# A first layer whose opening RMS norm is applied behind its product instead of ahead of it

### Which function is being tuned?

```python
def rms_norm(x, g, eps=1e-6):
    y = xf * lax.rsqrt(jnp.mean(xf * xf, axis=-1, keepdims=True) + eps)
    return y * g

def conformer_conv(u, dw, dw_b, ln_g, ln_b):
    a, gate = jnp.split(u, 2, axis=-1)          # 768 values, 768 gates
    v = a * jax.nn.sigmoid(gate)
    v = causal_depthwise_conv_31(v, dw) + dw_b
    return jax.nn.silu(layer_norm(v, ln_g, ln_b))

# layer 0
h = rms_norm(x, norm_mix_g[0])
u = h @ a_w_in[0]                               # 1024 x 1792
conv_out = conformer_conv(u[..., :1536] + a_b_glu[0], ...)
qm = rms_norm(u[..., 1536:].reshape(B, S, 4, 64), mem_q_norm_g[0])
mix = concatenate([conv_out, memory_attention(qm, mk, mv)])
x = x + mix @ w_out[0]
# then an MLP, a second layer with sparse attention, and two further blocks
```

### What was edited?

The tiles of x go into the product with only the norm's per-channel weight applied: ScalarE writes `ah` as x times the weight when a tile has landed, and VectorE writes `al`, the rest. ScalarE also squares the tiles, VectorE adds the squares up in `rb`, and TensorE sums this one tile over the partitions, once for all tokens as a row and once by token, after the product `value0`. VectorE then multiplies each bank of gates and values by the reciprocal roots in `rb` and writes it to a scratch tile; the sigmoid and the gating read that. For the queries, which have tokens on the partitions, ScalarE's copy takes the reciprocal root `rt` as its scale. GpSimd's split of the second slab waits for the last `al`. The silu of `c`, used much later, moves from the start to the end of the stage.

```diff
@@ conformer_pe
-        self.squares_pe(e, "n0", 8, 512)
-        normed = lambda k: D.at("n0", k)
+        scaled = lambda k: D.at("n0", k)
...
         def value(p0):
-            self.lin(e, f"value{p0}", W, 0, 8, [128 * (p0 + n) for n in range(2)], self.xact, normed)
+            self.lin(e, f"value{p0}", W, 0, 8, [128 * (p0 + n) for n in range(2)], self.xact, scaled,
+                     after=None if p0 else lambda: [D.at("n0", 7)],
+                     between=None if p0 else self.roots_once(e, "n0", "xin", True))
@@ conformer_act
+        self.warm(a, ACT.Sqrt)
         a.f(self.identR, self.ident, ACT.Copy).then_inc(*C.up())
+        for k in range(8):
+            a.wait_ge(*self.x_in[k].at("x"))
+            a.f(self.ah[:, k, :], self.x[:, k, :], ACT.Copy, scale=self.p("norm_mix_g0", k)).then_inc(
+                *C.up("n0", "hi", k))
+        a.f(self.rb[:, :], self.x[:, 0, :], ACT.Square).then_inc(*C.up("xin", "xsq", 0))
+        for k in range(1, 8):
+            sq, free = self.sq.take("xin", "xsq", k)
+            a.wait_ge(*free)
+            a.f(sq[:, :], self.x[:, k, :], ACT.Square).then_inc(*C.up("xin", "xsq", k))
         a.wait_ge(*self.small_in["masks"].at("masks"))
         a.f(self.rounded[:, 128:512], self.macc[:, 0:384], ACT.Copy).then_inc(*C.up())
-        a.f(self.mc[:, :], self.p("c", 0, 8), ACT.Silu).then_inc(*C.up("mc"))
-        self.warm(a, ACT.Sqrt)
-        self.squares_act(a, "n0", self.xtile, 8, 512, lambda k: self.x_in[k].at("x"))
-        self.root_act(a, "n0", 512, 1024.0, "eps6", (None, 0))
-        self.high_act(a, "n0", 8, 512, self.hi_of, (None, 0))
+        self.roots_act(a, "n0", True)
+        self.warm(a, ACT.Sigmoid)
 
         def gate(p0):
             for n in range(2):
-                a.wait_ge(*P.at(f"gate{p0}", n))
+                s = self.scr.of("gate", p0 + n)
+                a.wait_ge(*D.at(f"gate{p0}", n))
                 if p0:
                     a.wait_ge(*D.at("vp", p0 - 2 + n))
-                a.f(self.sg[n][:, :], self.ps.of(f"gate{p0}", n)[:, :], ACT.Sigmoid,
-                    bias=self.p("a_b_glu", 6 + p0 + n)).then_inc(*self.ps.give(C, f"gate{p0}", n))
+                a.f(self.sg[n][:, :], s[:, :], ACT.Sigmoid, bias=self.p("a_b_glu", 6 + p0 + n)).then_inc(
+                    *self.scr.give(C, "gate", p0 + n))
...
-        self.root_act(a, "nmem", 256, 1024.0, "eps6", D.at("n0", "value", 7))
+        self.root_act(a, "nmem", 256, 1024.0, "eps6", D.at("vp", 5))
...
-            a.f(self.aq[:, t, :], self.ps.of("aq", t)[:, 0:256], ACT.Copy).then_inc(*self.ps.give(C, "aq", t))
+            a.wait_ge(*D.at("n0", "rt"))
+            a.f(self.aq[:, t, :], self.ps.of("aq", t)[:, 0:256], ACT.Copy, scale=self.rt[:, t:t + 1]).then_inc(*self.ps.give(C, "aq", t))
@@ conformer_dve
+        for k in range(8):
+            self.part_dve(d, "n0", k, lambda k: self.p("norm_mix_g0", k))
+        for k in range(8):
+            self.tile_squares_dve(d, "xin", k)
         d.wait_ge(*self.small_in["masks"].at("masks"))
         self.taps_dve(d, 0)
         self.taps_dve(d, 1)
-        self.root_dve(d, "n0", 512)
-        self.scaled_dve(d, "n0", self.xtile, lambda k: self.p("norm_mix_g0", k), 8, 512, self.hi_of, self.lo_of,
-                        (None, 0))
+        self.roots_dve(d, "n0", True)
+
+        def rooted(name, key, n, j):
+
+            s, free = self.scr.take(key, j)
+            d.wait_ge(*free)
+            d.wait_ge(*P.at(name, n))
+            d.tt(s[:, :], self.ps.of(name, n)[:, :], self.rb[:, :], MUL).then_inc(*self.ps.give(D, name, n))
+            return s
+
+        def gate(p0):
+            for n in range(2):
+                rooted(f"gate{p0}", "gate", n, p0 + n)
 
         def value(p0):
             for n in range(2):
                 j = p0 + n
-                d.wait_ge(*P.at(f"value{p0}", n))
-                d.wait_ge(*C.at(f"gate{p0}", n))
-                d.stt(self.vp[:, j, 30:542], self.ps.of(f"value{p0}", n)[:, :], self.p("a_b_glu", j),
-                      self.sg[n][:, :], ADD, MUL).then_inc(*self.ps.give(D, f"value{p0}", n))
+                s = rooted(f"value{p0}", "value", n, j)
+                d.wait_ge(*D.now())
+                d.wait_ge(*C.at("gate", j))
+                d.stt(self.vp[:, j, 30:542], s[:, :], self.p("a_b_glu", j), self.sg[n][:, :], ADD, MUL).then_inc(
+                    *self.scr.give(D, "value", j))
                 D.mark("vp", j)
...
+        gate(0)
         value(0)
+        gate(2)
         self.conv_dve(d, 0, 0)
         value(2)
         self.conv_dve(d, 0, 1)
         self.taps_dve(d, 2)
+        gate(4)
```

More of the change, by code:

```diff
@@ L986, in conformer_pe @@
         e.wait_ge(*self.small_in["cst"].at("par"))
-        self.squares_pe(e, "n0", 8, 512)
-        normed = lambda k: D.at("n0", k)
+        scaled = lambda k: D.at("n0", k)
         def gate(p0):
-            self.lin(e, f"gate{p0}", W, 0, 8, [768 + 128 * (p0 + n) for n in range(2)], self.xact, normed)
+            self.lin(e, f"gate{p0}", W, 0, 8, [768 + 128 * (p0 + n) for n in range(2)], self.xact, scaled)
         def value(p0):
-            self.lin(e, f"value{p0}", W, 0, 8, [128 * (p0 + n) for n in range(2)], self.xact, normed)
+            self.lin(e, f"value{p0}", W, 0, 8, [128 * (p0 + n) for n in range(2)], self.xact, scaled,
+                     after=None if p0 else lambda: [D.at("n0", 7)],
+                     between=None if p0 else self.roots_once(e, "n0", "xin", True))
         def mkv(l):
@@ L1136, in conformer_act @@
             a.f(self.ah[:, j, :], s[:, :], ACT.Copy).then_inc(*C.up("silu", j))
+        a.f(self.mc[:, :], self.p("c", 0, 8), ACT.Silu).then_inc(*C.up("mc"))
         self.tiles_act(a, "out0", self.after_conf)
```

### What did one profiled run look like?

The page is one execution under the profiler, slowest core; times in us unless marked ns, Lnnn a source line. Parts: engine busy times, 40 slices in busy tenths (PEclk is TensorE's granted clock), DMA queues, the critical chain, the costliest instruction groups (busy, mean ns, idle before and its releaser), DMA issues.

```text
span 3661.1 us, 46242 instructions
## 1 busy us (share of the span) xinstructions
PE 3438.3 (94%) x19739; PEld 2709.0 (74%) x19739; DVE 1874.9 (51%) x2862; ACT 748.9 (20%) x1635; POOL 1681.9 (46%) x550
## 2 busy tenths in 40 slices
PE   6989999989999999999999988799999998889998
PEld 5757888886668887778878667678887775668886
DVE  2344445536755446544482465664437667653333
ACT  2242111225531111100102522110002224220001
POOL 4414565870035645666655001456555520636552
PEclk9999999997899999999999878999999999999999
DMA  4112333330013433343223000422223533413221
GB/s 146 61 33 69 132 110 127 106 121 13 1 35 103 138 115 104 109 138 97 94 81 110 29 2 14 138 98 92 93 100 136 203 105 127 155 53 104 92 93 46
DMA packets 253677, 340.75 MB, mean 93 GB/s; under 512 B 9760, under 2 KB 186144, under 8 KB 250912
## 3 DMA queue, kind: packets, MB, share of 16 engines
q1 hardware_dynamic: 230960, 301.51, 25.1%
q10 hardware_dynamic: 22512, 36.28, 2.8%
HBM read 308.15 MB, written 25.43 MB: 91 GB/s over the span
## 4 chain that ended last, share of the span: by engine, by line
PE 82%; DVE 10%; ACT 3%; POOL 2%; issue 1%; DMA 1%; ACTq 0%; DVEq 0%; SPq 0%; POOLq 0%
PE bank L113 80%; PE bank L116 2%; DVE scr L136 1%; DVE al L146 1%; POOL wlo L136 1%; POOL raw L142 1%; ACT ah L131 1%; DVE scr L146 1%; DVE rb L136 1%; DVE st L151 1%; ACT L131 0%; DVE yl L136 0%; DVE x L136 0%; DMA raw<-in_b_w_in 0%; POOL whi L143 0%
## 5 line engine op out<-in xcount | busy, mean ns | idle before, releaser
L143 POOL TENSOR_SCALAR whi<-raw 128x2048 fp32r<-128x2048 f32 x241 | 485.5, 2014 | 1888.2 <-PE bank L113 1179.6
L136 POOL TENSOR_TENSOR wlo<-raw,whi 128x2048 fp32r<-128x2048 f32 x241 | 1137.6, 4720 | 20.1
L113 PE MATMUL bank<-ah,whi 128*128 128x512 f32 x2408 | 963.2, 400 | 44.9 <-DVE al L136 22.9
L113 PE MATMUL bank<-ah,wlo 128*128 128x512 f32 x2408 | 954.7, 396 | 0.0
L113 PE MATMUL bank<-al,whi 128*128 128x512 f32 x2408 | 947.6, 397 | 0.0
L113 PEld LDWEIGHTS bank<-ah,whi 128*128 128x128 f32 x2408 | 454.0, 189 | 171.3 <-issue 25.7
L113 PEld LDWEIGHTS bank<-ah,wlo 128*128 128x128 f32 x2408 | 453.9, 189 | 111.0
L113 PEld LDWEIGHTS bank<-al,whi 128*128 128x128 f32 x2408 | 454.0, 189 | 110.2 <-issue 1.2
L113 PE MATMUL bank<-hh,whi 128*128 128x512 f32 x1040 | 412.5, 397 | 0.0
L113 PE MATMUL bank<-hl,whi 128*128 128x512 f32 x1040 | 410.8, 395 | 0.0
L113 PE MATMUL bank<-hh,wlo 128*128 128x512 f32 x1040 | 410.7, 395 | 0.0
(11 more groups left out here) (426 smaller groups left out, 4200.3 us busy)
## 6 DMA issues: line engine op xcount, KB each, us to landing
raw<-in_w_in SPq DMA_DIRECT2D x34, 1024.0 KB, 5.2
raw<-in_w_mlp_in SPq DMA_DIRECT2D x32, 1024.0 KB, 5.6
raw<-in_w_mlp_out SPq DMA_DIRECT2D x32, 1024.0 KB, 6.3
raw<-in_w_ada SPq DMA_DIRECT2D x24, 1024.0 KB, 5.8
raw<-in_ffn_w_gate SPq DMA_DIRECT2D x22, 1024.0 KB, 5.3
raw<-in_ffn_w_up SPq DMA_DIRECT2D x22, 1024.0 KB, 5.3
raw<-in_ffn_w_down SPq DMA_DIRECT2D x22, 1024.0 KB, 5.0
raw<-in_w_ffn_in SPq DMA_DIRECT2D x22, 1024.0 KB, 5.0
```

What stands on the lines that cost most here:

```text
L113: return self.eng.matmul(out, lhsT, rhs, start=start, stop=stop, skip_group_check=True)
L136: return IDLE if self.eng is None else self.eng.tensor_tensor(out, a, b, op)
L143: return self.eng.tensor_scalar(out, a, s1, s2, op0, op1)
```

### What were the times without the change?

| what | value |
|---|---|
| median of 3 runs | 3653.13 us (3644.2 to 3659.81) |
| profiled execution, its own time | 3662.95 us |
| profiled execution, span | 3661.1 us |
| TensorE (PE) busy, share of the span | 3438.3 us, 94% |
| VectorE (DVE) busy | 1874.9 us, 51% |
| GpSimd (POOL) busy | 1681.9 us, 46% |
| ScalarE (ACT) busy | 748.9 us, 20% |
| chain that ended last, share of PE | 82% |
| chain in 0 to 160 us, share of PE | 73.1% |

### What was predicted before the run?

TensorE was taken to bound the kernel; a 15.9 us earlier `gate2`, less 2.5 us for low clock, left about 13.4 us: 3653.1 - 13.4 = 3639.7 us. Predicted 3640 us, between 3629 and 3651 us.

### Faster or slower?

The kernel needs nearly the same time, 0.19% less.

The changed kernel takes 3645.93 us (median of 20 runs, 3638.3 to 3654.36), the kernel before 3651.96 us (20 runs, 3644.2 to 3663.44). The ratio is 0.9981 with a 95% interval of 0.9972 to 0.9989: 4 to 10 us faster, 6.0 us by the medians.

The account below looks back on a forecast made before the run.

Parts of the forecast that it names:

- The early start: Kernel start: first product can start at about 14.6 us, set by the first slab's split, 23.7 us earlier.
- The first two products: `gate0` and `value0`: 14 slow matmuls in 5.7 us, 82 at 0.23 us each, ending near 28.5 and 39.7 us.
- Then TensorE sums for the roots: After `value0`: TensorE sums the squares for the roots, estimated at 1.6 us.
- delays nothing: Second slab's split on GpSimd: held back to about 18.5 us, done by about 26 us, without delaying anything.
- The term for the root: Before `gate2`: its banks come free after root, reciprocal and two multiplies, about 5.6 us; start at about 46.9 us.
- The second spell of low clock: After the wait before `gate2`: 14 matmuls at 0.41 instead of 0.23 us, costing 2.5 us.
- The lead lasts: Stages behind `gate2`: bound by TensorE, so the lead of about 13.4 us should last to the end.
- forecast of 13.4 us: Whole kernel: lead left from 15.9 us at `gate2` after 2.5 us for low clock, giving 3639.7 us.
- The additional multiplies: VectorE's twelve multiplies: beside longer matmul work, should be hidden after `gate0`.
- The rival, one more slice of low clock: Shifted work brings another 91.5 us slice at 0.7, costing 27 us: 3667 us; no chance of its own given.

### Why was the prediction right in its direction and half of its size?

The main cause of the measured outcome: the change starts TensorE 23.2 us earlier (first product at 15.09 us, before at 38.28) and gives 15.9 us back ahead of the third product. About half of that was forecast (7.8 us): TensorE's sums and its wait for the root, which now lie between the second product and the third. The other half was not: VectorE's sum of the squares, which the roots need, was held up by GpSimd's weight splits. The seven adds took 24.35 us; with the squares in PSUM and nothing else changed they took 5.44 us, the third product started 7.9 us earlier, and the kernel took 3634.4 us where the kernel before had 3650.3 and the changed one 3645.9.

The measured 3645.93 us lies inside the forecast range of 3629 to 3651 us, but the mechanism was right only in part: the range was wide enough to take in a wait that was not in the sum.

- **The early start held.** The forecast had the first product at 14.6 us, set by the first slab's split. It came at 15.09 us, released by that split, whose second instruction took 4.82 us beside VectorE's first steps instead of 4.49. The tiles of x were in time.
- **The first two products held.** They were forecast to end at 39.7 us, though the terms given for it (14.6, 5.7 and 82 times 0.23 us) sum to 39.2. The last matmul of the second product starts at 40.05 us. The 62.8 us from which the forecast counted the third product's lead is a VectorE step; the product itself started at 62.60 us in the kernel before. Neither slip weighs beside the next step.
- **The step that failed: "Then TensorE sums for the roots" right behind the second product.** It took for granted that the sum of squares and the convolution's two tap tensors would be finished by then; VectorE's time for them was never added up, and the GpSimd splits beside them were only checked for being in time themselves ("delays nothing"). In the changed kernel the adds ended at 44.0 us, so TensorE waited 3.6 us. The sums behind this wait, estimated at 1.6 us, took 3.0 us at a granted clock of 0.65; with the squares in PSUM they followed the product at once and took 1.9 us at 1.00. Then the tap tensors, in VectorE's order ahead of the reciprocals, kept these from starting until 50.5 us, beside another split, though ScalarE's root was done at 47.8 us. The third product started at 55.27 us instead of the 46.9 forecast, 8.4 us late.
- **The term for the root was sized right.** It was to cost 5.6 us: root, reciprocals, two multiplies, since all six banks were taken. TensorE waited 5.54 us there with the squares in PSUM, with the third slab's split held back until the tap tensors were made, and with the tap tensors moved behind the multiplies; it waited 8.24 us only in the changed kernel, where the tap tensors end just ahead of the reciprocals. With the squares in PSUM the third product started at 47.35 us, 0.45 us from the forecast.
- **The second spell of low clock came, and cost less.** It was priced at 14 matmuls, 2.5 us. After the idle 8.24 us the granted clock was 0.52 (the level of 1.2 GHz) from 55.27 to 58.8 us and 1.00 (2.4 GHz) behind it. About 8 matmuls were slow, about 1.5 us at 0.19 us each.
- **The lead lasts, as far as the medians show.** Of 7.3 us at the third product 6.1 were left at 200 us, about what the spell of low clock behind it takes, and the medians differ by 6.0. With the squares in PSUM the lead was 15.3, then 13.7, and 16.0 us by the medians; with the split held back it was 15.3, 13.7 and 14.4 us. The forecast of 13.4 us was that of a kernel whose adds aren't held up. The additional multiplies were hidden, as forecast: between 0 and 300 us TensorE waits for one of them only once, the 8.24 us for the root.
- **The rival, one more slice of low clock, did not come at its price.** It would have meant 3667 us. The changed kernel's row has three slices at 0.7 instead of two, but a slice beside one of them rose, and the mean granted clock of the profiled executions is 0.962 against 0.961 before. Between 200 and 284 us the lead of the changed kernel's profiled execution shrank from 6.1 to 2.8 us while its clock was lower (0.93 and 0.83 in the stretches 200 to 250 and 250 to 300 us, against 0.97 and 0.86 before). The three variants of it (squares in PSUM, split held back, tap tensors behind the multiplies) lost 0.5 to 1.1 us there, the one with the squares in PSUM at 0.90 in both stretches, so the clock's part in the loss is not shown. What sets the clock in those stretches was not tried and stays open.

The trace of before had signs of this. Its own two tap tensors took 6.61 us, and the two GpSimd instructions beside them 5.36 and 2.84 us instead of 4.5 and 1.9:

```profile
17.71 6.61 DVE L136 TENSOR_TENSOR dg<-macc,par 128x992 f32<-128x992 f32 x2 [9.42 <-DMA macc<-in_masks]
...
17.92 5.36 POOL L136 TENSOR_TENSOR wlo<-raw,whi 128x2048 fp32r<-128x2048 f32 x1
...
23.24 2.84 POOL L143 TENSOR_SCALAR whi<-raw 128x2048 fp32r<-128x2048 f32 x1
```

And later in it there are steps of the kind of `al`, with two inputs in SBUF (duration min/median/max in ns, first and last start in us):

```profile
L146 DVE SCALAR_TENSOR_TENSOR al<-x,par,ah x40: 740/746/5097, 319.1 to 2413.4; 128x512 fp32r<-128x512 f32 x40
```

The median is 746 ns, but three of the forty, at 1443.15, 1450.48 and 1830.68 us, took 5.0 to 5.1 us, each beside a GpSimd instruction of 4.9 us. The profile counts such a wait as busy time: in the changed kernel VectorE is busy 11.69 of the 12 us from 20 to 32 us, and no wait of VectorE is listed between 17 and 56 us.

The Trainium skill, "SBUF — State Buffer", section "Who interferes with whom", states that a VectorE instruction with two SBUF inputs contends with a GpSimd instruction that reads SBUF, that the contention is an exclusive lock in which the order of issue decides who blocks, and that an instruction with at most one SBUF input outside the 2-port modes does not contend. The traces agree: 3.5 us for an add with both inputs in SBUF beside splits, 0.78 us with one of them in PSUM beside the same splits.

### What carries over to other kernels?

When a change moves VectorE work to where GpSimd is busy, price it by its operands: beside back-to-back splits of GpSimd, two instructions of 1.9 and 4.6 us for a slab of weights, each add with two SBUF inputs cost 3.5 us instead of 0.78, and a chain of them loses again at every link. Writing one operand to an idle PSUM bank, or holding back a split that isn't needed yet, removed this at no cost that TensorE saw in this kernel. And when a reduction is moved behind a product, walk the whole in-order stream of the engine that finishes it: two tap tensors with nothing to do with the norm cost 2.7 us by standing ahead of the reciprocals.

### What did the runs show of the hardware that was not expected?

- The contention is lopsided. Seven adds lost 19 us (24.35 against 5.44) while a GpSimd split beside them grew from about 6.5 to about 7.3 us (1.90 + 4.6 against 2.35 + 4.92).
- The two tap tensors took 6.59 us together beside a split in the changed kernel, 5.07 us across the end of one split and the start of the next with the squares in PSUM, and 2.29 us with none beside them, when the split was held back.
- A wait of TensorE of 3.6 us (changed kernel) or 5.0 us (tap tensors moved behind the multiplies) ahead of the small sums was followed by a lower granted clock already in the sums, 0.65 and 0.50: the 512-column one took 2.06 and 2.05 us there, and 1.10 us at 1.00 where it came right behind the product.
- The granted clock read 1.00 beside the first 14 matmuls of the changed kernel, which took 6.06 us, a little longer than the first 14 of the kernel before at 0.51 (5.7 us).
